# A hybrid decoder layer: the first head's attention operands are loaded during the last pair of stage 1, and its halo tiles come last

## The edit

HEAD0 is allocated before stage 1, and the two buffers X become views of it. Once the rows of x have been used for the last time, the loads of head 0 are issued on the SyncE queue in pair 15, behind the store of its queries: the keys of pairs 0 to 14, the block marks (oh), the values of pairs 0 to 14, the queries and choices of pairs 0 to 13. What is left of head 0 is loaded at the start of stage 2 (h0_rest), ahead of head 1, and TensorE waits for it at query block 14. Head 0 runs its query blocks first and its halo steps last; the other heads keep their order. Blocks are numbered in the order in which they run.

```diff
@@ allocation
+        HEADS = [sbT("HEAD0", [128, S + NQ + 64 * 65], BF16)]
-        X = [sbWI("X%d" % i, [128, 4, D]) for i in range(2)]
+        X = [HEADS[0][:, i * 8192:(i + 1) * 8192].bitcast(F32).rearrange("p (t d) -> p t d", t=4) for i in range(2)]
+        KX = [HEADS[0][0:96, 0:S]]
+        QX = [HEADS[0][0:96, S:S + NQ]]
+        VX = [HEADS[0][:, S + NQ:S + NQ + 64 * 65].rearrange("p (t d) -> p t d", d=65)]
@@ stage 1, SyncE, pair p, behind the store of QT and ahead of the stores of LR and V
+                        if p == NP - 1:
+                            e.wait_ge(hn_ok, 4 * NP)
+                            e.wait_ge(one_ok, 1)
+                            e.wait_ge(kt_out[0], 16 * (NP // 2)); e.wait_ge(kt_out[1], 16 * (NP // 2 - 1))
+                            e.dma_start(out=KX[0][0:64, 0:15 * 512], in_=KT_s[0:64, 0:15 * 512]).then_inc(h0_in, 16)
+                            e.dma_start(out=KX[0][64:96, :], in_=oh).then_inc(h0_in, 16)
+                            e.wait_ge(v_out[0], 16 * (NP // 2)); e.wait_ge(v_out[1], 16 * (NP // 2 - 1))
+                            e.dma_start(out=VX[0][:, 0:60, 0:64], in_=V_s[0][:, 0:60, :]).then_inc(h0_in, 16)
+                            e.wait_ge(qt_out[0], 16 * (NP // 2)); e.wait_ge(qt_out[1], 16 * (NP // 2 - 1))
+                            e.dma_start(out=QX[0][0:64, 0:14 * 256], in_=QT_s[0:64, 0:14 * 256]).then_inc(h0_in, 16)
+                            e.wait_ge(ns_out, 16 * (NP - 1))
+                            e.dma_start(out=QX[0][64:96, 0:14 * 256], in_=NS_s[0:32, 0:14 * 256]).then_inc(h0_in, 16)
@@ stage 1, VectorE, pair p
+                        if p == NP - 1:
+                            e.wait_ge(hn_ok, 4 * NP)
+                            e.memset(VX[0][:, :, 64:65], 1.0).then_inc(one_ok, 1)
@@ stage 2, order of the steps
-            for h in range(8):
-                for g in range(4):
-                    steps.append((h, -1, g))
+            blocks = [(0, i) for i in list(range(NP)) + [-1]] + [(h, i) for h in range(1, 8) for i in range(-1, NP)]
+            for h, i in blocks:
+                number[(h, i)] = len(number)
+                for j in range(4 if i < 0 else 2 * i + 2):
+                    steps.append((h, i, j))
...
@@ stage 2, SyncE
-                    for i in range(2):
-                        e.dma_start(out=KX[i][64:96, :], in_=oh).then_inc(oh_in, 16)
+                    e.dma_start(out=KX[0][0:64, 15 * 512:S], in_=KT_s[0:64, 15 * 512:S]).then_inc(h0_rest, 16)
+                    e.dma_start(out=QX[0][0:64, 14 * 256:NQ], in_=QT_s[0:64, 14 * 256:NQ]).then_inc(h0_rest, 16)
+                    e.dma_start(out=QX[0][64:96, 14 * 256:NQ], in_=NS_s[0:32, 14 * 256:NQ]).then_inc(h0_rest, 16)
+                    e.dma_start(out=VX[0][:, 60:64, 0:64], in_=V_s[0][:, 60:64, :]).then_inc(h0_rest, 16)
+                    e.dma_start(out=KX[1][64:96, :], in_=oh).then_inc(oh_in, 16)
...
-                    load_head(0)
                     load_head(1)
@@ stage 2, TensorE
-                    e.wait_ge(oh_in, 32)
-                    e.wait_ge(one_ok, 3)
+                    e.wait_ge(h0_in, 80)
+                    e.wait_ge(one_ok, 1)
+                    e.wait_ge(zb_ok, 1)
...
+                        if (h, i, j) == (0, 14, 0):
+                            e.wait_ge(h0_rest, 64)
@@ stage 2, VectorE
-                    for i in range(2):
-                        e.memset(VX[i][:, :, 64:65], 1.0).then_inc(one_ok, 1)
-                    e.memset(ZB[:], 0.0).then_inc(one_ok, 1)
+                    e.memset(ZB[:], 0.0).then_inc(zb_ok, 1)
+                    e.memset(VX[1][:, :, 64:65], 1.0).then_inc(one_ok, 1)
```

More of the change, by code:

```diff
@@ L171, in _ @@
                     for g in range(2):
-                        e.dma_start(out=X[g][:], in_=xs[g * 512:(g + 1) * 512, :].rearrange("(t p) d -> p t d", p=128)).then_inc(x_in[g], 16)
+                        e.dma_start(out=X[g], in_=xs[g * 512:(g + 1) * 512, :].rearrange("(t p) d -> p t d", p=128)).then_inc(x_in[g], 16)
                     for g in range(2, 8):
@@ L297, in build @@
             ns_out = sem("ns_out"); lr_out = sem("lr_out")
+            h0_in = sem("h0_in")
+            one_ok = sem("one_ok")
             p1_act = sem("p1_act"); p1_dve = sem("p1_dve"); p1_pool = sem("p1_pool")
@@ L324, in _ @@
                             e.wait_ge(hn_ok, 4 * p + 4)
-                            e.dma_start(out=X[p % 2][:], in_=xs[(p + 2) * 512:(p + 3) * 512, :].rearrange("(t p) d -> p t d", p=128)).then_inc(x_in[p % 2], 16)
+                            e.dma_start(out=X[p % 2], in_=xs[(p + 2) * 512:(p + 3) * 512, :].rearrange("(t p) d -> p t d", p=128)).then_inc(x_in[p % 2], 16)
                         if p >= 1:
@@ L981, in build @@
         WD2 = sbT("WD2", [128, 6, D], BF16)
-        HEADS = [sbT("HEAD0", [128, S + NQ + 64 * 65], BF16)]
         WD1 = HEADS[0][:, 0:16 * D].rearrange("p (m n) -> p m n", m=16)
@@ L988, in build @@
             HEADS.append(sb("HEAD1", [128, S + NQ + 64 * 65], BF16))
-            KX = [t[0:96, 0:S] for t in HEADS]
-            QX = [t[0:96, S:S + NQ] for t in HEADS]
-            VX = [t[:, S + NQ:S + NQ + 64 * 65].rearrange("p (t d) -> p t d", d=65) for t in HEADS]
+            KX.append(HEADS[1][0:96, 0:S])
+            QX.append(HEADS[1][0:96, S:S + NQ])
+            VX.append(HEADS[1][:, S + NQ:S + NQ + 64 * 65].rearrange("p (t d) -> p t d", d=65))
             PP = [sb("PP%d" % i, [128, 512], BF16) for i in range(5)]
@@ L1010, in build @@
             PM = ps("PM", [128, 512])
+            blocks = [(0, i) for i in list(range(NP)) + [-1]] + [(h, i) for h in range(1, 8) for i in range(-1, NP)]
+            number = {}
             steps = []
@@ L1015, in build @@
             head_end = {}
-            for h in range(8):
-                for g in range(4):
-                    steps.append((h, -1, g))
[L1019 to L1023, removed]
+            for h, i in blocks:
+                number[(h, i)] = len(number)
+                for j in range(4 if i < 0 else 2 * i + 2):
+                    steps.append((h, i, j))
+                ends[(h, i)] = len(steps)
                 head_end[h] = len(steps)
@@ L1029, in build @@
             oh_in = sem("oh_in")
-            one_ok = sem("one_ok")
+            zb_ok = sem("zb_ok")
+            h0_rest = sem("h0_rest")
             s_ok = sem("s_ok")
@@ L1112, in qk @@
                         hb = h % 2
-                        if n == 0 or steps[n - 1][0] != h:
-                            e.wait_ge(hd_in[hb], 64 * (h // 2 + 1))
+                        if (h, i, j) == (0, 14, 0):
+                            e.wait_ge(h0_rest, 64)
+                        if h >= 1 and steps[n - 1][0] != h:
+                            e.wait_ge(hd_in[hb], 64 * ((h + 1) // 2))
+                            if h == 1:
+                                e.wait_ge(oh_in, 16)
+                                e.wait_ge(one_ok, 2)
                         if n >= 4:
@@ L1142, in pv @@
                         h, i, j = steps[n]
-                        o = h * (NP + 1) + i + 1
+                        o = number[(h, i)]
                         ob = OB[o % 2]
@@ L1271, in _ @@
                     d.put(e.memset(SSQ[:], 1.0))
[L1272 to L1279, removed]
+                    for h, i in blocks:
+                        output(h, i)
+                        if (h, i) in work_at:
+                            f, g = work_at[(h, i)]
+                            tasks[f](g)
+                        if (h, i) in down_at:
+                            down_weight(down_at[(h, i)])
                     p2_end = d.n
@@ L1285, in _ @@
                     wait_phase1(e)
[L1286 to L1293, removed]
+                    for o, (h, i) in enumerate(blocks):
+                        e.wait_ge(ao_ok, o + 1)
+                        if i < 0:
+                            e.dma_start(out=AT_s[NP * 256:NQ, h * 64:(h + 1) * 64], in_=AO[o % 2][0:NH, 0, :]).then_inc(ao_out[o % 2], 16)
+                        else:
+                            e.dma_start(out=AT_s[i * 256:(i + 1) * 256, h * 64:(h + 1) * 64].rearrange("(qh p) d -> p qh d", p=128), in_=AO[o % 2][:]).then_inc(ao_out[o % 2], 16)
             def wait_phase2(e):
```

## The program it belongs to

```python
h = rmsnorm(x, norm1_g) * (1.0 + sc1) + sh1
z = h @ w_in
q, k, v, xr, gr = jnp.split(z, [512, 1024, 1536, 2048], axis=-1)
q = rmsnorm(q, q_norm_g)   # per head, 8 heads of 64
k = rmsnorm(k, k_norm_g)
attn = moba_attention(q, k, v)      # each query: its own block of 256 keys (causal) and the best 3 earlier ones
lru = rg_lru(causal_dwconv(xr)) * gelu(gr)
mix = concat([rmsnorm(lru), rmsnorm(attn)])
x = x + g1 * (mix @ w_out)
# then the feed-forward sub-layer: up-projection, width-3 conv, SiLU gate, down-projection
```

## Where the time went without the edit

| what | value |
|---|---|
| time, median | 3438.76 us (lowest 3437.65) |
| the profiled execution: its time, its span | 3436.75 us, 3435.2 us |
| PE busy | 2919.2 us (85%) |
| ACT busy | 2380.5 us (69%) |
| DVE busy | 1624.1 us (47%) |
| exponentials of stage 2, L1190 | 1088.5 us busy in 2208, first at 1073.7 us, last at 2224.3 |

### One profiled run, no edit

The page is one execution under the profiler, slowest core; times in us unless marked ns, Lnnn a source line. Parts: engine busy times, 40 slices in busy tenths (PEclk is TensorE's granted clock), DMA queues, the critical chain, the costliest instruction groups (busy, mean ns, idle before and its releaser), DMA issues. The chain is left out here.

```text
span 3435.2 us, 81502 instructions; the slowest of 8 cores (3421.8 to 3435.2 us)
## 1 busy us (share of the span) xinstructions
PE 2919.2 (85%) x26151; PEld 1793.3 (52%) x26151; DVE 1624.1 (47%) x3842; ACT 2380.5 (69%) x4503; POOL 623.9 (18%) x830
## 2 busy tenths in 40 slices
PE   3576767676755999999999999979999999999998
PEld 1233333343333565665655556546666666666665
DVE  1366666666661222313112102246666666666665
ACT  0586877777754989989899999935554555545554
POOL 0113132323231010100111100012222222222222
PEclk8698888888886999999999999989999999999999
DMA  8312121212106141332425203111111111111100
GB/s 249 109 56 79 56 79 56 79 59 76 34 28 120 48 100 40 95 70 94 108 71 137 44 9 109 50 63 35 35 36 52 50 35 35 35 53 50 35 14 26
DMA packets 154612, 223.98 MB, mean 65 GB/s; under 512 B 11232, under 2 KB 118368, under 8 KB 152864
## 3 DMA queue, kind: packets, MB, share of 16 engines
q1 hardware_dynamic: 149856, 210.32, 21.0%
q0 software_dynamic: 4352, 8.46, 1.0%
HBM read 166.18 MB, written 52.58 MB: 64 GB/s over the span
## 5 line engine op out<-in xcount | busy, mean ns | idle before, releaser
L1190 ACT ACTIVATE PP<-SB 128x512 bf16<-128x512 f32 (+1 forms) x2208 | 1088.5, 762 | 62.7 <-PE SB L1133 42.3
L1531 ACT ACTIVATE ACC<-PU,FCB,FCW 128x256 f32<-128x256 f32 x704 | 394.8, 563 | 566.4 <-PE PU L1440 564.6
L1440 PE MATMUL PU<-HT,WUP 128*128 128x258 bf16 x5632 | 731.1, 274 | 45.9 <-DVE ACC L1614 37.5
L1440 PEld LDWEIGHTS PU<-HT,WUP 128*128 128x128 bf16 x5632 | 533.9, 98 | 259.0 <-issue 113.4
L1163 PEld LDWEIGHTS OB<-HEAD,PP 128*128 128x128 bf16 x8576 | 452.9, 99 | 348.3 <-issue 307.4
L1163 PE MATMUL OB<-HEAD,PP 128*128 128x65 bf16 x8576 | 629.8, 195 | 0.5 <-ACT PP L1190 0.2
L1133 PE MATMUL SB<-HEAD 96*128 96x256 bf16 x2048 | 567.5, 277 | 0.0
L1132 PE MATMUL SB<-HEAD 96*128 96x256 bf16 x2048 | 566.5, 277 | 0.4
L1609 DVE SCALAR_TENSOR_TENSOR ACC<-PU,FCW,ACC 128x256 f32<-128x256 f32 x704 | 336.4, 482 | 399.2 <-ACT ACC L1531 399.1
L1685 POOL TENSOR_TENSOR ACTT<-ACC 128x256 bf16<-128x256 f32 x352 | 256.4, 729 | 901.4 <-ACT ACC L1535 901.4
L1215 DVE RECIPROCAL RD<-OB 128x2 f32<-128x2 f32 x128 | 21.8, 170 | 794.4 <-PE OB L1163 690.5
(11 more groups left out here) (199 smaller groups left out, 3396.8 us busy)
## 6 DMA issues: line engine op xcount, KB each, us to landing
X<-xs SPq DMA_DIRECT2D x16, 2048.0 KB, 9.4
STG<-w_up SPq DMA_DIRECT2D x22, 1024.0 KB, 5.3
STG<-w_ada SPq DMA_DIRECT2D x16, 1024.0 KB, 7.6
XD<-xs SPq DMA_DIRECT2D x16, 1024.0 KB, 5.1
out<-XD SPq DMA_DIRECT2D x16, 1024.0 KB, 5.0
STG<-w_down SPq DMA_DIRECT2D x11, 1024.0 KB, 5.1
WIS<-w_in SPq DMA_DIRECT2D x8, 1280.0 KB, 14.6
WAS<-w_ada SPq DMA_DIRECT2D x4, 2048.0 KB, 14.7
```

The source lines that it names most:

```text
L1190: e.activation(out=PP[n % 5][:, 0:w], in_=SB[n % 4][:, 0:w], func=AF.Exp, scale=0.125).then_inc(p_ok, 1)
L1440: ins = e.matmul(PU[n % 3][:, 0:258], lhsT=WUP[:, kc, lo:lo + 128], rhs=HT3[q % 2][:, kc, :], start=kc == 0, stop=kc == 7)
L1531: e.activation(out=ACC[k % 3][:, half, :], in_=PU[n % 3][:, 0:256], func=AF.Identity, scale=FCW[:, mm, 0:1], bias=FCB[:, mm:mm + 1]).then_ ...
```

## Expected

Where the change acts, the prediction took the kernel to be bound by one wait, for head 0's loads: 3438.8 - 25.2 + 1 + 2 = 3416.6 us. It predicted 3416 us, between 3408 and 3427.

## Measured

The kernel now needs 0.63% less time.

| | before | after |
|---|---|---|
| undisturbed times, us | 3434.12 to 3438.76 | 3414.54, 3415.55 |
| ratio of the two | | 0.9937, 95% interval 0.9908 to 0.9965 |
| span of the slowest core in the profiled execution | 3435.2 us | 3412.5 us |
| mean span of the eight cores | 3428.9 us | 3402.5 us |

The kernel is 0.6% faster, about 22 us (by the interval, 12 to 32 us). (The medians of all runs, 3438.2 and 3468.5 us, are not to be compared: one of the four runs before and two of the four after were disturbed on one or the other half of the chip.)

What follows compares the result with a forecast made beforehand.

Steps and rivals of the forecast that it cites:

- the first head's loads were the only thing on the path from 1046 to 1071 us: Start of stage 2: from 1046.4 to 1071.64 us the path holds nothing but head 0's loads; 25.2 us gained.
- they would be done ahead of stage 1's end when issued in pair 15: End of stage 1: loads begun at 987 us, even at twice 21.0 us, are done by 1029, ahead of 1046.
- The bare table load of ScalarE: Start of stage 2: the 1.28 us table load, half hidden under halo scores before, stands behind one short score; costs 1 us.
- The first modulation piece: Stage 2: it queues behind head 1's loads and TensorE comes to it with less lead; 2 us allowed.
- The low granted clock at the start: Start of stage 2: TensorE, all but idle before, still starts at granted clock 0.50 after the old start; counted as nothing.
- The strongest case against it: End of stage 1: early loads hold up its last stores by 18 us; with 12 us for outputs, 3447 us; no own chance.
- Outputs of the first small blocks: Stage 2, part of the case against: these outputs, caught in head 1's transfers, cost 12 us more.

## Afterwards

### Why the prediction was right

The prediction was that the time would fall by 22 us to 3416 us, because 25 us between the end of stage 1 and TensorE's first score of stage 2 held nothing but the first head's loads. The cause was right; that the size agrees to the microsecond is in part luck, as the last point below says. The main cause, shown: TensorE's first score now comes 0.4 us after ZB is zeroed (the tile that VectorE zeroes when stage 1 has ended), where it came after 25.9 us (means of eight cores). With the early loads alone undone, and order and place as in the change, it comes after 26.9 us and the time is that of the kernel before (ratio 1.0004, 0.9986 to 1.0022).

Step by step:

- That the first head's loads were the only thing on the path from 1046 to 1071 us: held. With them gone no long wait stands there; TensorE is busy 22.1 of the 25.6 us from 1046.0 to 1071.6 on the slowest core.
- That they would be done ahead of stage 1's end when issued in pair 15: held, with much room. On the slowest core they were issued from 988 to 1005 us and the last store of stage 1 landed at 1046; on all cores the values took 16.2 to 19.7 us to land.
- The bare table load of ScalarE, put at 1 us: it cost nothing. The first exponential starts 1.9 us after the first score on core 2, against 2.1 before (means of eight cores 2.0 and 2.1), so the table load delayed it as much beside the halo scores as it does now.
- The first modulation piece (a piece of weights that VectorE sums up and hands to TensorE; its load is queued behind head 1's), put at 2 us: right in the mean. TensorE waits for that sum on seven of the eight cores, 0.9 to 5.0 us, 2.0 us over all eight, where it had not waited for it before; on the core that became the slowest it is 5.0 us, as in the rows below, and VectorE there waited 4.5 us for the piece itself. But stage 2 as a whole took 1151.0 us against 1150.2, so most of this does not show in the sum.
- The low granted clock at the start, expected to be as before and priced at nothing: it was lower before. TensorE had done nothing for 30.6 us and was granted 0.50, the 1.2 GHz level, in the 9.3 us from the first exponential on. Now, after short work up to 1042 us and 5 us of waiting, it was granted 0.67 in the 10 us from the first exponential on, a mix of that level and the full 2.4 GHz. Stage 2 is no shorter for it.
- The strongest case against it, early loads that hold up stage 1's last stores: the mechanism exists and cost nothing that can be seen. On core 2 the issue of the early query load took 12.9 us, and the store of the recurrent output (LR) behind it went out at 1002.9 us where it had gone out at 994.3. But the next to need that store's buffer comes after 1034 us, and stage 1 ends no later (1043.1 us against 1044.3 in the mean).
- Outputs of the first small blocks, feared to cost 12 us beside head 1's loads: this exists too and cost little. On the slowest core VectorE waited 16.1 us up to 1120 us until stores of outputs had landed, but TensorE waited only 3.4 us for outputs, against 1.5 us on the slowest core before.
- Why 22 and not 25 us: this stays in part open. In the profiled executions the slowest core gained 22.7 us and the mean of the eight cores 26.4 us; but in the other execution after, 3415.55 us, the mean is 3407.0 us instead of 3402.5, and the gain of the mean thus 21.9 us. Stage 2 differs from core to core by 10 us before and 13 us after. The 3 us that the prediction took back for the table load and the modulation piece appear in the mean stage 2 as 0.8 us. That the sum met 3416 us therefore does not confirm them: the spread between cores and between executions is larger than 3 us.

Whom TensorE waited for from 1035 to 1120 us on the slowest core after (us in total, times, longest us):

```profile
PE PM L1209 <- DVE WD L1265: 5.0, 1, 5.0
PE SB L1163 <- DVE ZB L1227: 5.0, 1, 5.0
PE PT L444 <- DVE NS L850: 4.2, 1, 4.2
PE OB L1188 <- DVE AO L1247: 3.4, 2, 2.0
PE PN L462 <- ACT YSQ L638: 3.2, 1, 3.2
```

The first row is the modulation sum, the second the end of stage 1 (all that is left of a wait of 30.6 us). The third and the fifth were there before with the same 4.2 and 3.2 us, and the fourth is the wait for outputs.

The issues behind the strongest case against it, on the SyncE queue of core 2, first in the kernel before, then in the kernel after:

```profile
994.34 0.36 SPq L336 DMA_DIRECT2D LR_s<-LRN  x1
...
989.30 12.87 SPq L351 DMA_DIRECT2D HEAD<-QT_s  x1
...
1002.90 0.62 SPq L356 DMA_DIRECT2D LR_s<-LRN  x1
```

The halo steps behind the query blocks are not a gain of their own. With the order alone put back the first score waits 6.9 us for the last pair's small loads and the mean span is 3409.3 us, 6.9 us above the kernel after. As far as this shows, the order only removes that remainder of the same wait.

What the wait was made of: with head 0's values alone loaded late, first in the queue, it is 12.8 us, and they land in 10.6 to 11.9 us. In the kernel before the same load took 21.9 to 24.4 us to land, behind the head's other loads, with the DMA engines full. About half of the wait was thus the load that the trace names, the values (1 MB, which the program writes in pieces of 128 bytes: 64 of every 65 elements of the tile), and half the loads that travelled ahead of it and beside it. The Trainium skill, page "DMA: Bandwidth & Descriptors", section "Specifications", gives 512 bytes as the least transfer for full rate. The trace agrees in direction only: 1 MB of values nearly alone took 10.6 to 11.9 us, and 960 KB of keys in long rows, with other loads behind them, 7.3 to 9.6 us; the two loads differ in more than their pieces, and no run changes the pieces alone.

### What to carry to other kernels

Where a stage begins with loads and the engines stand still meanwhile, the time from the last store's landing to the first matmul is what there is to win, and it can be read off the timeline in two rows; here it was 25.9 us, and 25.5 us came back. Data that is ready earlier can be loaded in the stage before, into buffers that have just been used for the last time; what is not ready is then best given to the work that can be put last, so that the start does not wait for the remainder either. The releaser that the trace names is the load that landed last, not necessarily all that costs: left late by itself, it made 12.8 of the 25.9 us. That moving it alone would have brought only part of the gain is an argument from this number; it was not run.

### What the runs showed of the hardware

- A load of values (128-byte pieces) holds up the issues behind it on its queue: with 1 MB of values ahead, the issue of a load of 64 KB took 8.12 us, where the same load's issue took 0.45 us in the changed kernel, with no values ahead of it. One of 448 KB behind keys, block marks and 960 KB of values took 12.7 to 15.6 us on the eight cores.
- 1 MB of head 0's values took 10.6 to 11.9 us to land first in the queue, and 21.9 to 24.4 us where it stood behind the head's other loads.
- With the values alone in flight the DMA engines were full at 128 to 130 GB/s. That holds for the whole load, which the trace records as packets of 2 KB and more (275 in 4.4 us, 128 GB/s, DMA share 1.07), and for the early load of 960 KB, which it records as packets below 512 bytes (5008 in 5.0 us, 130 GB/s, share 1.67).
- The same kernel's cores end stage 1 up to 11 us apart (1035.7 to 1046.4 us with the order put back), and not the same cores lead in every kernel. The runs do not show why.
